# Experts' first up product ahead of the loop, with its weights in a place of their own

### What is the reference?

```python
def _swiglu(x, w1, w3, w2):
    return (jax.nn.silu(x @ w1) * (x @ w3)) @ w2

def _moe(x, w_router, w1, w3, w2):
    ...
    logits = (xt @ w_router).astype(jnp.float32)
    top_v, top_e = lax.top_k(logits, TOP_K)
    gates = jax.nn.softmax(top_v, axis=-1)
    ...
    def run(args):
        xb, e = args
        return _swiglu(xb, w1[e], w3[e], w2[e])
    ...
    y = jnp.zeros((T, D), x.dtype).at[stok].add(yb[dest] * sg[:, None].astype(x.dtype))
```

### What does the change do?

The first unit's up weights get a place of their own (`FIRST_UP`, a part of the arena that holds the chosen rows at the stage's end), loaded ahead of all others of the stage; the four ring places take units 1 to 4. The row of zeros that lay there moves. TensorE computes the first unit's up product ahead of the loop, after the waits for the transposed rows, which move with it. The loop's rounds begin one product later: up(1), down(0), up(2), down(1), up(3), down(2), up(4) unless it is the last round, down(3). The code's alignment ahead of the loop, made before with `max_nops=0`, is now made with padding that is executed. SyncE's refills go in the order up, down instead of down, up.

```diff
+        FIRST_UP, ZERO_ROW = arena[:, 22528:26624], arena[0:1, 20480:20480 + D]
...
+        LAST_ROUND = 2 * U_EXPERT // RING - 1
...
-        def pe_moe_unit_up(pe, n, j, loads):
-
-            par, weights = (unit_base["experts"] + j) % 2, UP_RING[j]
-            pe.wait_ge(up_loaded[j], 16 * loads)
+        def pe_moe_unit_up(pe, n, j, weights, loaded, loads):
+
+            par = (unit_base["experts"] + j) % 2
+            pe.wait_ge(loaded, 16 * loads)
...
-                pe.addr_align(256, max_nops=0)
-
+                for b in range(2):
+                    pe.wait_ge(named(f"moe_bank_read{b}"), p * moe_reads(b) + moe_reads(b))
+                pe_moe_unit_up(pe, p * ALL_UNITS + n0, 0, FIRST_UP, named("first_up"), p + 1)
+                pe.addr_align(256)
                 with pe.Fori(0, N_EXPERTS // 2) as pair:
-                    with pe.Fori(0, 2 * U_EXPERT // RING) as i:
...
+                    with pe.Fori(0, LAST_ROUND + 1) as i:
...
                         def up(j):
-                            pe_moe_unit_up(pe, first + j, j, rounds + 1)
+                            r = j - 1
+                            passed = p * (RING_ROUNDS - 1) + pair * (LAST_ROUND + 1) + i if r == RING - 1 else rounds
+                            pe_moe_unit_up(pe, first + j, j, UP_RING[r], up_loaded[r], passed + 1)
...
-                        for b in range(2):
-                            pe.wait_ge(named(f"moe_bank_read{b}"), p * moe_reads(b) + moe_reads(b))
-                        up(0)
-                        with pe.If(pair + i > 0):
-                            pe_moe_unit_down(pe, first - 1, RING - 1, rounds)
                         up(1)
...
                         down(2)
-                pe_moe_unit_down(pe, p * ALL_UNITS + n0 + ALL_UNITS - 1, RING - 1, p * RING_ROUNDS + RING_ROUNDS)
+                        with pe.If(pair * (LAST_ROUND + 1) + i < RING_ROUNDS - 1):
+                            up(RING)
+                        down(3)
...
             def first_loads(freed):
+                sp.dma_start(FIRST_UP, source[0][:, 0:4096]).then_inc(named("first_up"), 16)
                 load_down(0, 0)
                 load_down(1, 1)
...
-                load_up(0, 0)
+                load_up(1, 0)
...
             def further_loads(p):
-                next_up(p, RING, 0)
-                whole = (ALL_UNITS - RING - 1) // RING
-                with sp.Fori(1, 1 + whole) as i:
+                whole = ALL_UNITS // RING - 1
+                with sp.Fori(1, whole) as i:
                     for j in range(RING):
+                        next_up(p, i * RING + j + 1, j)
                         next_down(p, i * RING + j, j)
-                        next_up(p, i * RING + j + 1, (j + 1) % RING)
```

More of the change, by code:

```diff
@@ L2674, in pe_experts @@
                     ins.then_inc(gathered, 1)
-                pe.addr_align(256, max_nops=0)
+                for b in range(2):
+                    pe.wait_ge(named(f"moe_bank_read{b}"), p * moe_reads(b) + moe_reads(b))
+                pe_moe_unit_up(pe, p * ALL_UNITS + n0, 0, FIRST_UP, named("first_up"), p + 1)
+                pe.addr_align(256)
                 with pe.Fori(0, N_EXPERTS // 2) as pair:
-                    with pe.Fori(0, 2 * U_EXPERT // RING) as i:
-                        rounds = p * RING_ROUNDS + pair * (2 * U_EXPERT // RING) + i
+                    with pe.Fori(0, LAST_ROUND + 1) as i:
+                        rounds = p * RING_ROUNDS + pair * (LAST_ROUND + 1) + i
                         first = p * ALL_UNITS + pair * (2 * U_EXPERT) + i * RING + n0
                         def up(j):
-                            pe_moe_unit_up(pe, first + j, j, rounds + 1)
+                            r = j - 1
+                            passed = p * (RING_ROUNDS - 1) + pair * (LAST_ROUND + 1) + i if r == RING - 1 else rounds
+                            pe_moe_unit_up(pe, first + j, j, UP_RING[r], up_loaded[r], passed + 1)
                         def down(j):
                             pe_moe_unit_down(pe, first + j, j, rounds + 1)
-                        for b in range(2):
-                            pe.wait_ge(named(f"moe_bank_read{b}"), p * moe_reads(b) + moe_reads(b))
-                        up(0)
-                        with pe.If(pair + i > 0):
-                            pe_moe_unit_down(pe, first - 1, RING - 1, rounds)
                         up(1)
@@ L2885, in pool_token_rows @@
                 pool.dma_start(token_rows[1 + t * P:1 + (t + 1) * P, :], x_tm[:, t, :]).then_inc(named("tokens_stored"), 16)
-            pool.memset(CHOSEN[0:1, 0, :], 0.0).then_inc(named("zero_row"), 1)
+            pool.memset(ZERO_ROW, 0.0).then_inc(named("zero_row"), 1)
             pool.wait_ge(named("zero_row"), 1)
-            pool.dma_start(token_rows[0:1, :], CHOSEN[0:1, 0, :]).then_inc(named("tokens_stored"), 16)
-            pool.dma_start(expert_rows[LAST * PLACES:LAST * PLACES + 1, :], CHOSEN[0:1, 0, :]).then_inc(named("rows_stored"), 16)
+            pool.dma_start(token_rows[0:1, :], ZERO_ROW).then_inc(named("tokens_stored"), 16)
+            pool.dma_start(expert_rows[LAST * PLACES:LAST * PLACES + 1, :], ZERO_ROW).then_inc(named("rows_stored"), 16)
         def pool_experts(pool):
@@ L2894, in pool_experts @@
             pool.wait_ge(named("tokens_stored"), 16 * (T + 1))
+            pool.wait_ge(stored, 16)
             with pool.Fori(0, passes(pool)) as p:
@@ L2944, in first_loads @@
                     sp.wait_ge(*freed[2])
-                load_up(1, 1)
+                load_up(2, 1)
                 if freed:
                     sp.wait_ge(*freed[1])
-                load_up(2, 2)
+                load_up(3, 2)
                 if freed:
                     sp.wait_ge(*freed[3])
-                load_up(3, 3)
+                load_up(4, 3)
                 load_down(3, 3)
             def further_loads(p):
-                next_up(p, RING, 0)
-                whole = (ALL_UNITS - RING - 1) // RING
-                with sp.Fori(1, 1 + whole) as i:
+                whole = ALL_UNITS // RING - 1
+                with sp.Fori(1, whole) as i:
                     for j in range(RING):
+                        next_up(p, i * RING + j + 1, j)
                         next_down(p, i * RING + j, j)
-                        next_up(p, i * RING + j + 1, (j + 1) % RING)
-                for n in range(RING * (1 + whole), ALL_UNITS):
+                for n in range(RING * whole, ALL_UNITS):
+                    if n + 1 < ALL_UNITS:
+                        next_up(p, n + 1, n % RING)
                     next_down(p, n, n % RING)
-                    if n + 1 < ALL_UNITS:
-                        next_up(p, n + 1, (n + 1) % RING)
             first_loads([last_reader[L + n - SLOTS] for n in range(SLOTS)])
```

### What did one profiled run look like?

How to read it: one execution, slowest core, us unless ns; L and a number is a source line. 1 busy time by engine, 2 the same in 40 slices (tenths; PEclk the granted TensorE clock), 3 DMA queues, 4 the chain that set the end, 5 groups by cost and what they waited for, 6 DMA issues and landing times.

```text
span 2644.5 us, 74267 instructions
## 1 busy us (share of the span) xinstructions
PE 2559.3 (97%) x34014; PEld 2164.0 (82%) x34014; DVE 963.9 (36%) x1799; ACT 362.4 (14%) x836; POOL 42.7 (2%) x74
## 2 busy tenths in 40 slices
PE   8999999889999999999999999998999999999998
PEld 8966778887698477876984778758999999999987
DVE  5663554633477723244676232440000000000002
ACT  1002241210100023401000234020000000000000
POOL 0000000000100000000000000010000000000000
PEclk9999999999999999999999999999999999999999
DMA  6444232004344543325435433387999999999996
GB/s 256 154 137 190 104 141 111 4 27 157 142 172 157 192 162 122 130 112 207 160 121 205 155 118 127 112 296 279 427 427 427 426 427 426 427 425 427 426 425 258
DMA packets 58055, 607.79 MB, mean 230 GB/s; under 512 B 7364, under 2 KB 7492, under 8 KB 12352
## 3 DMA queue, kind: packets, MB, share of 16 engines
q1 hardware_dynamic: 52272, 587.74, 55.8%
q0 software_dynamic: 5648, 18.07, 2.3%
HBM read 599.69 MB, written 6.09 MB: 229 GB/s over the span
## 4 chain that ended last, share of the span: by engine, by line
PE 81%; DMA 14%; DVE 2%; issue 2%; ACT 1%; SPq 0%; POOL 0%; DVEq 0%; ACTq 0%; POOLq 0%
PE bank L313 22%; PE bank L469 16%; DMA slot<-in_experts 13%; PE bank L2616 12%; PE bank L496 7%; PE bank L2629 6%; PE bank L323 5%; PE bank L1652 3%; PE bank L1218 3%; PE bank L1638 1%; PE bank L946 1%; PE bank L1239 1%; DMA arena<-token_rows,arena 1%; PE bank L2021 1%; PE bank L1311 0%
## 5 line engine op out<-in xcount | busy, mean ns | idle before, releaser
L2616 PE MATMUL bank<-arena,slot 128*64 128x84 f32 x14336 | 550.2, 238 | 24.5 <-issue 12.4
L2616 PEld LDWEIGHTS bank<-arena,slot 128*64 128x64 f32 x14336 | 533.5, 138 | 36.2 <-issue 29.5
L313 PE MATMUL bank<-h_cm,slot 128*128 128x256 f32 (+2 forms) x2032 | 446.9, 381 | 1.3 <-ACT h_cm L356 0.6
L313 PEld LDWEIGHTS bank<-h_cm,slot 128*128 128x128 f32 (+2 forms) x2032 | 382.4, 189 | 63.9 <-issue 9.7
L2809 DVE TENSOR_TENSOR ff<-ff,bank 128x168 f32<-128x168 f32 x112 | 36.9, 329 | 660.7 <-PE bank L2616 657.5
L2629 PE MATMUL bank<-ff,arena 128*64 128x84 f32 x5376 | 211.6, 237 | 3.0 <-issue 2.8
L2629 PEld LDWEIGHTS bank<-ff,arena 128*64 128x64 f32 x5376 | 200.9, 137 | 8.3 <-issue 7.1
L469 PE MATMUL bank<-arena 128*128 128x128 f32 x1584 | 187.7, 275 | 0.0
L469 PEld LDWEIGHTS bank<-arena 128*128 128x128 f32 x1584 | 182.2, 192 | 0.0
L323 PE MATMUL bank<-slot,h_cm 128*128 128x512 f32 (+1 forms) x320 | 135.0, 579 | 1.4 <-ACT h_cm L356 1.2
L469 PEld LDWEIGHTS bank<-h_cm,slot 128*128 128x128 f32 x1056 | 125.2, 198 | 9.9 <-issue 9.9
(11 more groups left out here) (441 smaller groups left out, 2564.5 us busy)
## 6 DMA issues: line engine op xcount, KB each, us to landing
slot<-in_experts SPq DMA_DIRECT2D x112, 2048.0 KB, 21.2
arena<-in_experts SPq DMA_DIRECT2D x84, 1024.0 KB, 16.9
slot<-in_ffn SPq DMA_DIRECT2D x22, 2048.0 KB, 8.1
h_cm<-in_experts SPq DMA_DIRECT2D x28, 1024.0 KB, 16.9
slot<-in_ffn SPq DMA_DIRECT2D x22, 1024.0 KB, 5.0
slot<-in_dense SPq DMA_DIRECT2D x11, 2048.0 KB, 7.5
slot<-in_dqk SPq DMA_DIRECT2D x8, 2048.0 KB, 8.6
slot<-in_g SPq DMA_DIRECT2D x8, 2048.0 KB, 8.2
```

Source lines behind the costliest of these rows:

```text
L313: ins = pe.matmul(ps[0:m, j * S:(j + 1) * S], w[:, k * width + c0:k * width + c0 + m], rhs[:, k, :], start=k == 0, stop=k == ks - 1)
L2616: ins = pe.matmul(bank[64 * c:64 * c + 64, m * PLACES:(m + 1) * PLACES], weights[:, c0:c0 + 64], CURRENT[:, k, :], start=k == 0, stop=k == ...
```

### What were the times without the change?

| | before |
| --- | --- |
| median of 3 runs | 2643.12 us (2642.01 to 2648.5) |
| profiled execution, its own time | 2646.27 us |
| its span | 2644.5 us |
| TensorE matmuls busy | 2559.3 us (97%) |
| up products of the experts (L2616) | 550.2 us, 112 units |
| down products of the experts (L2629) | 211.6 + 69.9 us |
| moved by DMA | 607.79 MB, mean 230 GB/s |
| DMA rate, 1840 us to near the end | 413 to 427 GB/s |
| chain that ended last | PE 81%, DMA 14%, DVE 2%, issue 2% |

### What did the forecast say?

Weights' transfers at 427 GB/s were taken to bound the experts' stage; its start would lose 10 us in place of 22.6, winning 12.5 us: 2630.5 us, between 2625 and 2637.

### Faster or slower?

New time over old: 1.0028, so close to no change.

| | before | after |
| --- | --- | --- |
| median | 2644.43 us (19 runs, 2639.36 to 2652.21) | 2650.97 us (19 runs, 2645.09 to 2663.25) |
| ratio | | 1.0028, 95% interval 1.002 to 1.0037 |
| profiled execution, span | 2644.5 us | 2661.4 us |
| up products of the experts, busy | 550.2 us (112 units) | 540.6 us (111 units) and 6.5 us (the first) |
| moved by DMA | 607.79 MB | 607.79 MB |

The change makes the kernel 0.28% slower by the ratio, 6.5 us by the medians. The profiled execution of after was the slowest of its 19. Of its span 5.7 us lie ahead of the experts' stage, in code that the change leaves alone (the last gather of the token rows was issued at 1773.68 and not at 1768.01 us). Another 5.6 us are this gather, which took 18.8 us to land and not 13.3.

The account below looks back on a forecast made before the run.

Parts of the forecast that it names:

- the transfers set the pace: Experts' stage: weights' transfers, 3 MB per unit, fill the DMA from 1840 us on at 427 GB/s; TensorE waits for slots.
- time can only be won at the stage's start: Windows from 1780 to 1840 us, where the DMA runs below 427 GB/s, lose 22.6 us in all.
- forecast gain of 12.5 us: At the experts' stage's start, 10 us would be lost in place of 22.6, so 12.5 us won.
- 2 MB loaded early: Before the first refill, 2 MB more (4.9 us) are already loaded, in time that the DMA had free earlier.
- refills that follow closely behind the first one: Condition of the 10 us loss: later refills follow closely, since up loads no longer queue behind a down product.
- the sum for the first refill: First product near 1784 us, plus 7.5, plus 4.9 for the second product: first refill at 1796.5 us, as late as before.
- to stand for some 15 us: DMA idle from about 1784 to 1798 us, some 15 us with partly used edges, less 4.9: 10 us lost.
- A second term: The second up product, which the first refill waits for, was put at 4.9 us (550.2 us for 112 products).
- the gaps inside the first round: TensorE gaps of 1.87 and 2.26 us in the middle of products; should they remain, 5 us of the gain go.
- its strongest way to a slower kernel: The 2 MB push the token rows' store and gathers back by 4.9 us, the code gap stays: 2648 us.

### Why was the prediction wrong?

The change was forecast to win 12.5 us, to 2630.5 us; the kernel took 2650.97 us, 6.5 us more than before. The main cause is the padding that is now executed at the loop's entry: 213 no-operations at 73 ns held TensorE's instruction stream for 15.5 us, right behind the first up product, while the DMA stood still for want of a free place. With only that padding jumped over again, the changed kernel took 2635.87 us, 0.28% faster than before by the ratio; and the kernel before with only its padding executed took 2654.03 us, 0.42% slower.

- That the transfers set the pace and that time can only be won at the stage's start held. The DMA ran at 425 to 427 GB/s from 1880 to 2600 us in both kernels, and 18.3 us lost ahead of the first refill less 12.6 us won behind it give the 5.7 us by which the stage is longer in the trace.
- The forecast gain of 12.5 us came from two things: 2 MB loaded early, and refills that follow closely behind the first one. Together they held in size in the traces: from the first refill to the last down product the stage took 818.0 us against 830.6, and 815.5 with the padding jumped over. Behind first refills at nearly the same time, 1795.3 and 1795.4 us, the DMA moved 385 and 396 GB/s with the padding jumped over, from 1800 to 1820 and to 1840 us, where 300 and 347 stood before. Against 427 GB/s that makes up some 6 us, and the 2 MB are 4.9 us at that rate (both estimates from these rows). No run took the two apart.
- The step that failed is the sum for the first refill, 1784 + 7.5 + 4.9 = 1796.5 us, "as late as before". It put the second product right behind the first and gave the padding, now executed between the two, no cost at all. In the trace the first product did start 0.8 us after the transposes, but the second came 15.47 us behind it, and the first refill 18.3 us later, counted from the gather's landing, than in the kernel before. The DMA, forecast to stand for some 15 us, moved 5 GB/s or less in each window from 1795 to 1825 us. A second term was too small: the second product was put at 4.9 us, the mean of all products, and took 7.44 us, and 6.51 us with the padding jumped over, both in part at a lower granted clock.
- With the jump put back the first refill was issued at 1795.42 us, where 1796.5 was forecast; that is luck, since the gather had landed 3.6 us sooner than before. Counted from the landing, the refill came 17.8 us later, where the sum makes it 15.2; the hole at the loop's entry, 2.70 us, is the size of the difference.
- The price stood in the change itself: an alignment to 256 instructions, whose padding can be up to 255 instructions long. The trace of before can't give the price of a no-operation, since it jumps over them; but a padding that is executed and has no row is a term with an unknown price, and not one of zero.
- That the gaps inside the first round may stay held, and they are in every trace: with the jump they are 0.27, 1.73 and 1.13 us, without alignment 2.25 and 1.09 us. The forecast took 5 us off its 12.5 for this case, which leaves 7.5; without the executed padding 8.7 us were won by the medians. That code arriving late makes these gaps fits the traces, though no run tests it alone: in the six traces one instruction queue moved 7 to 9 packets of some 16 KB from 1780 to 1860 us, and none from 1860 to 2600 us. With the jump the second gap stands 128 matmuls behind the first and the third 241 behind the second; in the changed kernel 113 matmuls lie between the gaps of 1.73 and 1.42 us. With as many weight loads that is 226 to 256 instructions, or 482. The Trainium skill, in "Runtime: NRT & Kernel Launch", section "Instruction fetch mechanics", says that code is fetched in 16 KiB blocks of 256 instructions, that crossing into a new one is mostly hidden, and that a taken branch out of the fetched window waits for its target. The spacing agrees, as one or two such blocks with the waits that also lie between, and so do the jumps of 4.87 us before and 2.73 us with the jump put back, during each of which one packet of that instruction queue moved; in the first round the crossings were not hidden, and the measurement decides.
- The prediction named as its strongest way to a slower kernel that the 2 MB push the gather of the token rows back. That isn't borne out: its last landing came 18.8 us after its issue in the profiled execution, but 9.7 and 15.1 us in the two other kernels with the same early load, and 12.3 to 15.4 us in the three without it. Three traces each can't exclude a small effect.
- What stays open: without the executed padding the stage is 11.4 to 12.4 us shorter in single traces, but the medians are only 8.7 us lower, 7.4 by the ratio of the runs with the jump, with an interval from 4.2 to 10.8. The gather's landing and the earlier stages vary by some 5 us between executions; whether they take the rest wasn't settled.

### What carries over to other kernels?

Padding that is executed in an instruction stream is work: count the instructions that an alignment can insert and ask whether they run while something waits for that engine. A change of several parts should be tried part by part: here one argument cost 15 us and hid the 8.7 us that the other parts won. Where transfers set the pace behind a start-up, read the distance from the last input's landing to the first refill and from there to the end; the two separated cost and gain in single traces, where whole spans of one kernel differed by more than the effect.

### What did the runs show of the hardware?

- A no-operation of TensorE, recorded with 13 ns, took 73 to 74 ns of the stream in two kernels (213 in 15.5 us, 218 in 16.1 us). A matmul with its weight load in the same stage takes 4.64 us / 128 = 36 ns, so a padding of 213 costs about as much as 430 matmuls with their weight loads (an estimate from these figures).
- One jump over a padding into the loop took 4.87 us in the kernel before and 2.73 us in the changed kernel with the jump: less in both than the no-operations it skips.
- The code of the loop shows no sign of being fetched again while it ran. Its 28 rounds hold 1,536 matmuls and weight loads each, and in all six traces the larger of the two instruction queues moved 7 to 9 packets of some 16 KB from 1780 to 1860 us and none from 1860 to 2600 us; the other moved 2 or 3 packets of some 8 KB in that time.
- In the hole between the first two up products of the changed kernel TensorE's granted clock fell to 0.50, its lower level (1.2 GHz), after the engine had stood idle. The second product, from 1817.22 to 1824.66 us, took 7.44 us, where later ones took 4.64. The windows (us, then PE, PEld, DVE, ACT and POOL busy, PEclk, DMA share, GB/s) show the fall and the return:

```profile
1800.00:1805.00 5.00, 1.76 (x50) 1.59 (x44) 0.33 (x1) 1.14 (x2) 0.00 (x0) 1.00 0.02 5
1805.00:1810.00 5.00, 0.00 (x0) 0.00 (x0) 0.00 (x0) 0.00 (x0) 0.00 (x0) 0.56 0.00 0
1810.00:1815.00 5.00, 0.00 (x0) 0.00 (x0) 0.00 (x0) 0.00 (x0) 0.00 (x0) 0.50 0.00 0
1815.00:1820.00 5.00, 2.78 (x40) 2.78 (x42) 0.00 (x0) 0.00 (x0) 0.00 (x0) 0.50 0.01 3
1820.00:1825.00 5.00, 4.72 (x96) 4.56 (x93) 0.20 (x1) 0.31 (x1) 0.00 (x0) 0.74 0.00 0
1825.00:1830.00 5.00, 5.00 (x139) 5.00 (x141) 0.13 (x1) 0.07 (x1) 0.00 (x0) 1.00 0.87 308
```
